# A routed encoder block on one core: logits from x2, index tables with fewer steps, expert rows moved in transfers of 64, and one weight load issued earlier

### What is the reference?

```python
h = rmsnorm(x, g_mix)
u, v, cb, cc, xc, ga, gb = split(h @ w_in)                  # w_in: 1024 x 7168
y_a = spatial_gate(gelu(u), gelu(v), w_s, b_s, g_sgu)
y_b = cb * short_conv(cc * xc, w_conv)
x2 = x + (sigmoid(ga) * y_a + sigmoid(gb) * y_b) @ w_out
h2 = rmsnorm(x2, g_ffn)
g_idx = argmax(h2 @ w_rg)                                   # 8 groups
top_l, top_i = top_k(e_logits of that group, 2)             # h2 @ w_re, 8 experts in a group
gate = softmax(h2 @ w_rg)[g_idx] * softmax(top_l)
y = sum over the two experts e of gate * ((silu(h2 @ w_gate[e]) * (h2 @ w_up[e])) @ w_down[e])
out = rmsnorm(x2 + y, g_final)                              # expert width 512
```

### What does the change do?

- The router logits are taken from x2 itself, transposed as soon as each half is there. The router's weights are multiplied by g_ffn once, and the logits by the row's 1/rms when they are read. What is stored for the experts is x2 / rms, now written by ScalarE; g_ffn is applied to the transposed rows in the copy out of PSUM.
- The choice of the two experts takes fewer VectorE steps: the logits of the other groups get a large negative number added, and the maximum over all 64 gives the expert id at once. The weights of the gates are computed for all tiles at the end of routing instead of tile by tile.
- The table product is issued behind the last ranks, ahead of the loop over passes, and two steps turn it into the scatter and gather ids. An empty place holds an id out of range; row ids are now 2 * token + k.
- Every gather and scatter has 64 rows, out-of-range ones skipped; the size classes are gone. Rank r of an expert stands in row 4 * (r mod 16) + r // 16 for even experts, and with r mod 16 turned round for odd ones.
- TensorE's order in routing changes. SyncE issues down of slot 1 and gate of slot 2 ahead of its wait for the last h2 tile, and up of slot 2 (2 MB) behind that tile's store but ahead of the waits for h2 in DRAM and for the logits.

```diff
 
-            for t in range(NT):
+            def store_h2(t):
                 sp.wait_ge(h2_ready, t + 1)
                 sp.dma_start(h2_dram[t * P:(t + 1) * P, :], h2p[:, t % 2, :, :].rearrange("p c q -> p (c q)")
                              ).then_inc(h2_stored[t % 2], 16)
+
+            for t in range(NT - 1):
+                store_h2(t)
             sp.wait_ge(o_done, 2 * NT)
             load_down(1, 1, 0)
             load_down(1, 1, 1)
             load_whole(2, 2, GATE)
+            store_h2(NT - 1)
+            load_whole(2, 2, UP)
             for b in range(2):
                 sp.wait_ge(h2_stored[b], 16 * NT // 2)
             sp.wait_ge(logits, NT)
             load_whole(1, 1, UP)
-            load_whole(2, 2, UP)
             load_down(2, 2, 0)
             load_down(2, 2, 1)
...
                 sp.dma_start(ring[:, t, 0:2 * D].rearrange("p (k d) -> p k d", k=2),
-                             y_dram.rearrange("(k t) d -> t k d", k=2)[t * P:(t + 1) * P]).then_inc(y_in[t], 16)
+                             y_dram.rearrange("(t k) d -> t k d", k=2)[t * P:(t + 1) * P]).then_inc(y_in[t], 16)
...
-            pool.iota(iota_r[:], pattern=[[1, CAP]], base=0, channel_multiplier=0,
+
+            pool.iota(iota_r[:], pattern=[[1, 16], [16, CAP // 16]], base=0, channel_multiplier=0,
                       allow_small_or_imprecise_dtypes=True).then_inc(consts, 1)
-            pool.iota(turn[:], pattern=[[0, CAP // 16], [-2, 16]], base=15, channel_multiplier=0,
+            pool.iota(iota_g[:], pattern=[[1, NG], [0, NE // NG]], base=0, channel_multiplier=0,
                       allow_small_or_imprecise_dtypes=True).then_inc(consts, 1)
-            pool.iota(idv[:].rearrange("p t k -> p (t k)"), pattern=[[P, NT], [T, 2]], base=1, channel_multiplier=1,
+            pool.iota(turn[:], pattern=[[-2, 16], [0, CAP // 16]], base=15, channel_multiplier=0,
+                      allow_small_or_imprecise_dtypes=True).then_inc(consts, 1)
+
+            pool.iota(idv[:].rearrange("p t k -> p (t k)"), pattern=[[2 * P, NT], [1, 2]], base=-OUT_OF_RANGE,
+                      channel_multiplier=2,
...
-            def by_size(size, move, s):
-                with pool.If(size > 1):
-                    move(s, SIZES[2])
-                with pool.Else():
-                    with pool.If(size > 0):
-                        move(s, SIZES[1])
-                    with pool.Else():
-                        move(s, SIZES[0])
-
-            def gather_rows(s, rows):
-                pool.indirect_dma_start(xg[s][0:rows, :], None, h2_dram,
-                                        bass.IndirectOffsetOnAxis(ap=gat_idx[0:rows, s:s + 1], axis=0),
+            def gather_rows(s):
+                pool.indirect_dma_start(xg[s], None, h2_dram,
+                                        bass.IndirectOffsetOnAxis(ap=gat_idx[:, s:s + 1], axis=0),
                                         bounds_check=T - 1, oob_is_err=False).then_inc(gathered[s], 16)
 
-            def scatter_rows(s, rows):
-                pool.indirect_dma_start(y_dram, bass.IndirectOffsetOnAxis(ap=sca_idx[0:rows, s:s + 1], axis=0),
-                                        ye[s][0:rows, :], None, bounds_check=2 * T - 1, oob_is_err=False
+            def scatter_rows(s):
+                pool.indirect_dma_start(y_dram, bass.IndirectOffsetOnAxis(ap=sca_idx[:, s:s + 1], axis=0),
+                                        ye[s], None, bounds_check=2 * T - 1, oob_is_err=False
                                         ).then_inc(scattered[s], 16)
...
-                by_size(size, gather_rows, s)
+                gather_rows(s)
 
             def scatter(e, n, s):
-                size = size_class(e)
...
-            def h2_transposes(t):
-                pe.wait_ge(h2_ready, t + 1)
+            def x2_transposes(t):
                 for h in range(2):
+                    pe.wait_ge(x2_ready, 2 * t + h + 1)
                     if t >= 1:
                         pe.wait_ge(h2T_ready, 2 * t - 1 + h)
                     for c in range(4):
-                        last = pe.transpose(bank[4 + h][:, c * P:(c + 1) * P], h2p[:, t % 2, 4 * h + c, :], ident[:])
+                        last = pe.transpose(bank[4 + h][:, c * P:(c + 1) * P],
+                                            resid[:, t, (4 * h + c) * P:(4 * h + c + 1) * P], ident[:])
                     last.then_inc(h2T_ps, 1)
 
...
+                        last = pe.matmul(bank[0][:, 0:NE], ones_r[:], member[:, q, :],
                                          start=(q == 0), stop=(q == NT - 1))
                 last.then_inc(prefix_done, 1)
 
             pe.wait_ge(zb_done, NJ + 1)
             pe.wait_ge(u_scaled, NJ + 1)
             out_proj(0)
-            out_proj(1)
-            h2_transposes(0)
+            out_proj(1, (0,))
+            x2_transposes(0)
+            out_proj(1, (1,))
+            router_logits(0)
             out_proj(2, (0,))
-            router_logits(0)
+            x2_transposes(1)
+            prefix(0)
             out_proj(2, (1,))
-            prefix(0)
-            h2_transposes(1)
+            router_logits(1)
             out_proj(3, (0,))
-            router_logits(1)
-            h2_transposes(2)
-            out_proj(3, (1,))
+            x2_transposes(2)
             prefix(1)
+            out_proj(3, (1,), slice(0, 2))
             router_logits(2)
-            h2_transposes(3)
+            out_proj(3, (1,), slice(2, NC))
+            x2_transposes(3)
+            prefix(2)
             router_logits(3)
-            prefix(2)
             prefix(3)
 
+            def tables(p):
+
+                pe.wait_ge(rv_ready, 2 * NT * p + 2 * NT)
+                for q in range(2 * NT):
+                    last = pe.matmul(bank[7][0:CAP, 0:NE], r_all[:, q, :], v_all[:, q, :], start=(q == 0),
+                                     stop=(q == 2 * NT - 1))
...
                                ).then_inc(ssq_ready, 1)
 
-            def act_h2T(t):
-                for h in range(2):
+            def act_h2T(t, halves=(0, 1)):
+                for h in halves:
                     act.wait_ge(h2T_ps, 2 * t + h + 1)
                     if t >= 1 and h == 0:
                         act.wait_ge(logits, t)
                     act.activation(h2T[:, 4 * h:4 * h + 4, :].rearrange("p c q -> p (c q)"),
                                    bank[4 + h], ACT.Copy).then_inc(h2T_ready, 1)
 
-            def act_exps(t):
-
+            def act_h2(t):
+                act.wait_ge(rst_ready, t + 1)
+                if t >= 2:
+                    act.wait_ge(h2_stored[t % 2], 16 * (t // 2))
+                act.activation(h2p[:, t % 2, :, :].rearrange("p c q -> p q c"),
+                               resid[:, t, :].rearrange("p (q c) -> p q c", c=NC), ACT.Copy, scale=rst[:, t:t + 1]
+                               ).then_inc(h2_ready, 1)
+
+            def act_gexp(t):
                 act.wait_ge(ngm_ready, t + 1)
-                act.activation(gexp[:], lg[:, 0:NG], ACT.Exp, bias=ngm[:], accum_out=gsum_e[:]).then_inc(gexp_done, 1)
-                act.wait_ge(e2_ready, t + 1)
-                act.activation(e2[:], eif[:, 0:1], ACT.Exp).then_inc(e2_done, 1)
+                act.activation(gexp[:], lg[:, 0:NG], ACT.Exp, bias=ngm[:], accum_out=gsum_e[:, t:t + 1]
+                               ).then_inc(gexp_done, 1)
 
             act_square(0)
+            act_h2T(0)
+            act_h2(0)
             act_square(1)
-            act_h2T(0)
-            act_exps(0)
+            act_gexp(0)
             act_h2T(1)
+            act_h2(1)
             act_square(2)
-            act_exps(1)
+            act_gexp(1)
             act_h2T(2)
+            act_h2(2)
+            act_gexp(2)
+            act_h2T(3, (0,))
             act_square(3)
-            act_h2T(3)
-            act_exps(2)
-            act_exps(3)
+            act_h2T(3, (1,))
+            act_h2(3)
+            act_gexp(3)
+            act.wait_ge(e2_ready, NT)
+            act.activation(e2[:], e2[:], ACT.Exp).then_inc(e2_done, 1)
...
+            dve.wait_ge(wr_in, 16)
+            dve.wait_ge(gcols_in, 16)
+            dve.tensor_tensor(wr[:, :, :], wr[:, :, :], gcols[:, 0, :].unsqueeze(2).to_broadcast([P, NC, NG + NE]),
+                              ALU.mult).then_inc(wr_scaled, 1)
...
                                   ).then_inc(msq_ready, 1)
-                dve.wait_ge(gffn_in, 16)
-                dve.wait_ge(rst_ready, t + 1)
-                if t >= 2:
-                    dve.wait_ge(h2_stored[t % 2], 16 * (t // 2))
-                    dve.wait_ge(h2T_ps, 2 * (t - 1))
-                dve.scalar_tensor_tensor(h2p[:, t % 2, :, :].rearrange("p c q -> p q c"),
-                                         resid[:, t, :].rearrange("p (q c) -> p q c", c=NC), rst[:, t:t + 1],
-                                         gffn.rearrange("p (q c) -> p q c", c=NC), ALU.mult, ALU.mult
...
             def route(t, ranks_of=None):
```

(176 more changed lines are left out.)

22 lines of the change are left out of this document (4 added, 18 removed).

### What did one profiled run look like?

How to read it: one execution, slowest core, us unless ns; L and a number is a source line. 1 busy time by engine, 2 the same in 40 slices (tenths; PEclk the granted TensorE clock), 3 DMA queues, 4 the chain that set the end, 5 groups by cost and what they waited for, 6 DMA issues and landing times. The chain is left out here.

```text
span 1420.1 us, 17021 instructions
## 1 busy us (share of the span) xinstructions
PE 1186.0 (84%) x5606; PEld 608.1 (43%) x5606; DVE 393.9 (28%) x753; ACT 239.4 (17%) x368; POOL 161.1 (11%) x291
## 2 busy tenths in 40 slices
PE   7999999999949997888777878787787878888870
PEld 6888888888823332223222322232232223222220
DVE  6755555564731111111111111111111111111115
ACT  6433223332201111001100110011011001100111
POOL 1000000000011211111111111111111111111101
PEclk9999999999969999999999999999999999999995
DMA  8533333335289999999999999999999999999964
GB/s 295 217 102 91 89 92 100 89 103 193 84 347 403 408 406 412 411 403 414 408 411 411 415 412 418 413 418 416 415 408 413 411 405 413 409 417 412 416 275 178
DMA packets 75858, 459.86 MB, mean 324 GB/s; under 512 B 13248, under 2 KB 13248, under 8 KB 26560
## 3 DMA queue, kind: packets, MB, share of 16 engines
q1 hardware_dynamic: 70560, 451.23, 80.1%
q0 software_dynamic: 5280, 8.40, 1.8%
HBM read 453.63 MB, written 10.81 MB: 327 GB/s over the span
## 5 line engine op out<-in xcount | busy, mean ns | idle before, releaser
L670 PE MATMUL bank<-ring,arena 128*64 128x512 f32 x2048 | 500.4, 638 | 165.1 <-DMA ring<-in_w_up 163.0
L670 PEld LDWEIGHTS bank<-ring,arena 128*64 128x64 f32 x2048 | 152.7, 145 | 510.1 <-issue 306.7
L694 PE MATMUL y_ps<-ring,arena 128*64 128x512 f32 x1024 | 233.8, 598 | 3.2 <-ACT arena L830 1.0
L1109 DVE COPY arena<-bank 128x512 f32<-128x512 f32 x64 | 44.3, 692 | 684.6 <-PE bank L658 684.6
L520 PE MATMUL bank<-ring_r 128*128 128x512 f32 x640 | 200.0, 394 | 8.6 <-DVE ring_r L882 8.6
L830 ACT ACTIVATE arena<-bank 128x256 f32<-128x256 f32 x64 | 24.5, 383 | 650.2 <-PE bank L682 650.2
L520 PEld LDWEIGHTS bank<-ring_r 128*128 128x128 f32 x640 | 119.7, 189 | 32.7 <-issue 8.6
L520 PE MATMUL bank<-ring_r,arena_r 128*128 128x512 f32 x320 | 125.2, 391 | 0.0
L694 PEld LDWEIGHTS y_ps<-ring,arena 128*64 128x64 f32 x1024 | 69.3, 136 | 119.6 <-issue 115.1
L442 POOL DMA_INDIRECT y_rows<-arena,sca_idx x64 | 56.9, 889 | 547.1 <-issue 492.6
L1119 DVE COPY arena<-y_ps 64x512 f32<-64x512 f32 x64 | 44.3, 693 | 152.3 <-PE y_ps L694 152.3
(11 more groups left out here) (151 smaller groups left out, 633.5 us busy)
## 6 DMA issues: line engine op xcount, KB each, us to landing
ring<-in_w_gate SPq DMA_DIRECT2D x128, 1024.0 KB, 22.3
ring<-in_w_up SPq DMA_DIRECT2D x128, 1024.0 KB, 28.4
ring<-in_w_down SPq DMA_DIRECT2D x128, 1024.0 KB, 28.5
arena<-in_w_in SPq DMA_DIRECT2D x56, 512.0 KB, 3.6
ring<-y_rows SPq DMA_DIRECT2D x4, 1024.0 KB, 7.9
arena<-in_w_out SPq DMA_DIRECT2D x7, 512.0 KB, 3.3
ring<-in_xT SPq DMA_DIRECT2D x4, 512.0 KB, 6.8
resid<-in_x SPq DMA_DIRECT2D x1, 2048.0 KB, 7.8
```

Of the source, the lines that this page charges most:

```text
L670: last = pe.matmul(bank[b][k * CAP:(k + 1) * CAP, :], xs[b][:, c, :], ring[:, 3 * s + k, c * FE:(c + 1) * FE], start=(c == 0), stop=(c == ...
L694: last = pe.matmul(bank[4 + b][h * CAP:(h + 1) * CAP, :], hidT[:, c, :], ring[:, 3 * s + DOWN, c * D + h * HALF:c * D + (h + 1) * HALF], s ...
L1109: dve.tensor_copy(xs[b].rearrange("p c r -> p (c r)"), bank[6]).then_inc(xs_ready, 1)
```

### How long did it take before?

| | |
|---|---|
| median of 3 runs | 1421.7 us (1421.61 to 1422.94) |
| the profiled execution | 1421.85 us, span 1420.1 us |
| PE busy | 1186.0 us (84%) |
| DVE, ACT, POOL busy | 393.9, 239.4, 161.1 us |
| mean granted TensorE clock | 0.951 of full speed |
| DMA packets | 75858, 459.86 MB |

### What happened to the run time?

Change in run time: +0.29%.

The changed kernel takes 1425.78 us (median of 11 runs, 1424.36 to 1426.77), the one before 1421.7 us; the ratio is 1.0029, 95% interval 1.0021 to 1.0037. The profiled execution has a span of 1423.3 us against 1420.1 us.

What follows compares the result with a forecast made beforehand. Expert weight traffic, 402 MB at about 412 GB/s, was taken as the bound. Start -7.6, empty packets +4.6, fanning -5.5 (steady part -1), combine and tail -0.5 us led to a forecast of 1412.5 us, range 1403 to 1421.

Steps and rivals of the forecast that it cites:

- If neighbouring rows share an engine, fanning evens the rows: Gathers and scatters: 33 fewer 4 KB rows on the fullest engine each direction, -11 us, half counted as uncertain.
- the steady part: Expert stage once running: -1 us, with +4.6 us for empty packets and -5.5 us for fanning.
- Empty packets: Software queue: transfers of 64 rows add 4,960 empty packets, 310 per engine, at 15 ns each, +4.6 us.
- The way to slower that the prediction named: DMA engines: empty packets cost some 60 ns each, +18.6 us, fanning gives nothing, ending at 1432 us; slower 0.08.
- Start: Routing up to the first experts: weights issued earlier and the DMA gap covered, -7.6 us in sum.
- the pause of 4.3 us behind the filled ring: DMA idles 4.3 us until first gate and up products free a slot; the earlier first expert covers it.
- The start of the weights: Next weights, issued ahead of the last h2 tile's store instead of behind it: about 3.3 us earlier.
- The logits of tile 2: Put before the last output projection: 1.98 / 2 = 1.0 us, with up to 1 us of waits.
- The logits of tile 3: Taken from x2, they miss the scale wait and 2 us product: some 4 to 5 us earlier.
- the first expert: End of routing: starts about 8 us earlier, against a ring filled 3.3 us earlier, covering the DMA gap.
- From the logits to the first expert: Routing: fewer VectorE steps and missing size branches take about 3 us from 22.7 us.
- Combine and tail: End of the kernel, after the experts: -0.5 us.

### Why was the prediction wrong?

The prediction was 1412.5 us, 9 us faster; the measured time is 1425.78 us, 4.1 us slower, also outside the range of 1403 to 1421 us.

**Main cause.** The full rows of the gathers and scatters lie on half of the DMA engines. The change puts rank r of an expert in row 4 * (r mod 16) + r // 16 of 64, and 41 of the 64 experts have at most 16 rows, so it is mostly rows 0, 4, 8 and so on that are full. Rows 4j, 4j + 1, 4j + 32 and 4j + 33 share an engine, as the groups of packets show, so the first 16 ranks lie on eight engines: 262 of 424 groups of four rows have no full one, against 121 of 357 with the other layout. Each weight load has 16 landings, and TensorE starts only behind the last (at 1354.52 us for expert 62, with the last at 1354.4 us), so the slower half sets the pace of the expert stage. Shown by: the 16 landings of one load about 20 us apart, in two groups of eight, against 2 to 4 us once only the layout of the 64 rows was changed (ranks 0 to 15 to rows 0, 2, 4 and so on, called the other layout below); by DMA at half its rate, some 210 GB/s, for 15 us at the end of the weights; and by the time with that layout, 1408.29 us, 17.5 us less from two iota patterns, the constants that number the rows. With the transfers of 64 rows and the change's layout taken over alone into the kernel before, it took 1428.01 us instead of 1421.39 us, so this part of the change costs 6.6 us and the rest of it brings about 3 us.

Against the kernel before, all of the loss lies between experts 8 and 23 (7.5 us). Behind that both take 624 to 625 us for 40 experts, and the changed kernel with the other layout takes 617.0 us. So the kernel before was uneven too: at expert 62 its landings are 12.4 us apart. By the rows counted its fullest engine should have had 48 rows fewer than the changed kernel's in that stretch, 7.9 us by an estimate of 0.165 us a row; why it isn't faster there is open.

**Step that failed: "If neighbouring rows share an engine, fanning evens the rows", -5.5 us.** Fanning means that ranks which stood in neighbouring rows are put four rows apart. The condition was named, but no row spoke for what the layout needs, rows up to three apart on one engine, and the sum priced only its good side. The groups of packets show two neighbours on an engine, with the two rows 32 further on, and so the same fanning does harm: counted from the routing, the fullest engine gets 254 full rows instead of 156, where the forecast had 66 fewer. The transfers of 64 fanned rows alone, in the kernel before, took 1428.01 us, 6.6 us more up to the last VectorE instruction, where the steady part was forecast at -1 us (-5.5 us for fanning, +4.6 us for empty packets).

**Empty packets, +4.6 us.** The number was right, 10,240 packets in the software queue against 5,280. In the stretch from 600 to 1300 us its share rose from 2.3 to 2.6% of 16 engines, 34 us of engine time for 3,482 packets more, 10 ns each; 15 ns had been estimated from the profile before. In the records the 4-byte packets of that stretch take 57.2 us instead of 26.5, 8.8 ns for each one more, and 9 ns in the median. By the same sum that is about 3 us instead of 4.6; no run isolates it. They aren't the cause: with all of them, and the full rows evenly laid, the kernel takes 1408.29 us. The way to slower that the prediction named was the wrong one: no run shows 60 ns for an empty packet.

**Start, -7.6 us: the mechanism held, the size didn't.** The forecast had the weights start 3.3 us earlier and the pause of 4.3 us behind the filled ring go. Experts 1 to 8 start 4.06 us earlier, and with transfers of 16, 32 or 64 contiguous rows put back into the changed kernel it takes 1418.56 us, 3.4 us less than before up to the last VectorE instruction. Three terms were too large.
- The start of the weights moved by 1.95 us, not 3.3. The last output projection ends 3.2 us later, at 382.68 instead of 379.46 us, where 2 had been allowed. The logits of tile 2 now stand ahead of its last part, and the forecast put them at 1.0 us by halving a row of 1.98 us that is one tile's product. In the kernel after they take 1.91 us there:
```profile
376.59 1.91 PE L599 MATMUL bank<-wr,ring 128*128 128x72 f32 x16
```
- The logits of tile 3 come 0.97 us earlier, not 4 to 5. Their own path did get shorter as forecast: from the end of the last projection to their read it is 6.2 us instead of 10.4, 4.2 us less. But the projection's delay of 3.2 us takes most of this back, and the forecast counted that delay against the weights and not against the logits. Two things hold the logits up further. ScalarE squares x2 (385.21 us, 1.05 us) between the copies of the two halves of the transposes, which costs 0.9 us at most. And the granted clock of TensorE is 0.50 of full speed from 386 to 389 us, after TensorE had waited 1.35 us for x2, and the products of the second half take about 2.0 us; in the run with the other layout it is still 1.00 there behind a wait of 1.36 us, and they take 1.11 us. ScalarE of the kernel after, from the timeline:
```profile
384.72 0.60 ACT L798 ACTIVATE ring<-y_ps 128x512 f32<-128x512 f32 x1 [5.07 <-PE y_ps L587]
385.21 1.05 ACT L790 ACTIVATE zc<-resid 128x1024 bf16<-128x1024 f32 x1
...
386.25 0.59 ACT L798 ACTIVATE ring<-y_ps 128x512 f32<-128x512 f32 x1
```
- The table is ready at 396.63 us instead of 401.24 us, 4.6 us earlier, but the first gather index is copied at 398.80 us. GpSimd waits for h2 in DRAM, and the store of its last tile, issued at 389.33 us, stands behind 4 MB of weights issued from 382.70 us on: it lands at 397.37 us, 8.0 us after its issue, where it took 2.9 us before (384.28 to 387.22 us). So 1.3 us of the gain were lost (in the kernel before the copy followed the table by 0.9 us), and the first expert starts 2.9 us earlier, not 8. From the logits to the first expert it is 20.7 us instead of 22.7, 2.0 us less where 3 were forecast. That was still enough to close the gap in DMA from 4.3 to 1.1 us.

**Combine and tail, -0.5 us.** This brought nothing. From the first read of the scattered rows to the end of the last VectorE instruction it is 22.3 us before and 22.4 us after, though a token's two rows are now read as 8 KB in one piece.

The landings show how a few rows can slow 402 MB. The first halves of gate and up of expert 62 have 32 landings, the first at 1332.1 us and the last at 1354.4 us, and TensorE, which had waited for them for 2.0 us, starts on them right behind the last:
```profile
1354.52 8.78 PE L667 MATMUL bank<-ring,arena 128*64 128x512 f32 x32 [2.01 <-DMA ring<-in_w_up]
```

### What carries over to other kernels?

In a stage that DMA bounds, ask what the fullest engine carries, and not only for the mean rate or the number of packets: from 600 to 1300 us the mean of 409 GB/s against 412 GB/s looked harmless, and it says nothing of the 17.5 us that another layout brings. The fullest engine tells which way the time goes, but here not by how much. Before rows are laid out for the engines, measure how a transfer of that length deals them out, by one run with another layout and the spread of its landings. And a load issued ahead of a store that others wait for takes time from them: behind 4 MB of weights the store landed after 8.0 us instead of 2.9.

### What wasn't expected of the hardware

- Indirect transfers of 64 rows put neighbouring rows on an engine in pairs (contiguous rows: 138 groups RR... of 420, and 13 R....), and the same 64 rows in another order changed the time from 1425.8 to 1408.3 us.
- An empty row costs about 10 ns of an engine (2.6% against 2.3% of 16 engines over 700 us, for 3,482 packets more; 9 ns in the median of the records), but the page's HBM counter takes it as full: it shows 20.97 MB written, which is 1,024 stored rows and 4,096 scattered ones of 4 KB, where only 1,024 of the latter were filled.
- From the start of the last VectorE instruction to the end of the span it is 10.7 to 10.8 us in seven of eight profiled kernels and 4.4 us in one, the one with two transfers of 32 rows. The last output lands 3.9 us after that start in both kinds. No run here says why.
